# A decoder step whose prologue runs in another order: constants, Silu, conditioning blocks and weight transposes are moved

## What was changed

GpSimd makes all constants first and issues its loads (gate triangles, state rows, layer vectors) only after the second conditioning row was copied out. ScalarE loads x ahead of the vectors, and does Silu ahead of the vector loads; the gate weight load and the router weight load are issued later. TensorE does conditioning block 0 ahead of the x transposes, and the vector transposes behind them; conditioning block 1 follows the sum of squares. The transposes of gate weights and pooling buffers are moved out of the prologue, into the first projection ahead of its second and third weight block (`weights_tr`, `weights_in`); the small `gs` transposes of both layers go together, the buffers have a bank of their own. The vectors land in `pst` instead of `hf`.

```diff
@@ -248,7 +248,7 @@
     xrow = x[:].rearrange("p a b -> p (a b)")
     y0 = [htok[:, b, :] for b in range(NBLK)]
     y1 = [hrow[:, 0:D], hrow[:, D:2 * D], xrow[:, 0:D]]
-    vrow = hrow[0:NV, 2 * D:2 * D + DEPTH * P].rearrange("p (a b) -> p a b", b=P)
+    vrow = pst[0:NV, 0:DEPTH * P].rearrange("p (a b) -> p a b", b=P)
     NEWROWS = NS_TOK + BUF
     sps = hrow[:, 0:H * NEWROWS].rearrange("p (h t) -> p h t", t=NEWROWS)
     iota_i = rstd[:, 0:P].bitcast(I32)
@@ -491,19 +491,9 @@
         step(g.memset(ident[:], 0.0))
         step(g.affine_select(out=ident[:], in_=ident[:], compare_op=ALU.not_equal, fill=1.0, base=0,
                              pattern=[[-1, P]], channel_multiplier=1))
-        step(g.memset(ones[:], 1.0))
-        step(g.memset(gs_raw, 0.0))
-        g.memset(eps[:], EPS).then_inc(const, 1)
-
-        for b in range(NSEQ):
-            for l in range(DEPTH):
-                gp.dma_start(gs_raw[b * TS:(b + 1) * TS, l * H:(l + 1) * H, NS_TOK + b * TS:NS_TOK + (b + 1) * TS],
-                             d['sgu_w'][l, :, 0:TS, 0:TS].rearrange("h t s -> t h s")).then_inc(aux_in, 16)
-        gp.dma_start(buf_raw[0:NSEQ * BUF], d['state_pool'].rearrange("l b r c -> (b r) l c")).then_inc(aux_in, 16)
-        load_layer(0)
-
-        for l in range(DEPTH):
-            gp.dma_start(o[3][l, :, 0:BUF - TS, :], d['state_pool'][l, :, TS:BUF, :]).then_inc(stored, 16)
+        g.memset(ones[:], 1.0)
+        step(g.memset(eps[:], EPS))
+        g.nop().then_inc(const, 1)
         g.affine_select(out=below[:], in_=ones[:], compare_op=ALU.is_gt, fill=0.0, base=0,
                         pattern=[[1, P]], channel_multiplier=-1)
         step(g.iota(iota_i[:], pattern=[[1, P]], base=0, channel_multiplier=0))
@@ -513,8 +503,19 @@
         g.memset(pp[:, :, 0:PADP], 0.0)
         g.memset(logit[:], 0.0).then_inc(zeroed, 1)
         g.memset(idx_now[:], 0).then_inc(y_free, 1)
-
-        gp.wait_ge(prep_cp, 4)
+        step(g.memset(gs_raw, 0.0))
+
+        gp.wait_ge(row_out, 2)
+        for b in range(NSEQ):
+            for l in range(DEPTH):
+                gp.dma_start(gs_raw[b * TS:(b + 1) * TS, l * H:(l + 1) * H, NS_TOK + b * TS:NS_TOK + (b + 1) * TS],
+                             d['sgu_w'][l, :, 0:TS, 0:TS].rearrange("h t s -> t h s")).then_inc(aux_in, 16)
+        gp.dma_start(buf_raw[0:NSEQ * BUF], d['state_pool'].rearrange("l b r c -> (b r) l c")).then_inc(aux_in, 16)
+        load_layer(0)
+
+        for l in range(DEPTH):
+            gp.dma_start(o[3][l, :, 0:BUF - TS, :], d['state_pool'][l, :, TS:BUF, :]).then_inc(stored, 16)
+        gp.wait_ge(prep_cp, 6)
         step(g.affine_select(out=gw[:], in_=gw[:], compare_op=ALU.is_ge, fill=0.0, base=0,
                              pattern=[[0, DEPTH * H], [1, P]], channel_multiplier=-1))
         g.affine_select(out=gs[:], in_=gs[:], compare_op=ALU.is_ge, fill=0.0, base=P - NS_TOK,
@@ -613,19 +614,17 @@
 
         act.dma_start(crow[0:1, :], d['c_prompt']).then_inc(c_in, 16)
         act.dma_start(crow[1:ROWS, :], d['c_sample']).then_inc(c_in, 16)
+        for b in range(2):
+            act.dma_start(xtok[:, b, :], d['x_prompt'][0, b * P:(b + 1) * P, :]).then_inc(x_in, 16)
+        act.dma_start(xtok[0:NS_TOK, 2, :], d['x_sample'].rearrange("b t d -> (b t) d")).then_inc(x_in, 16)
+        act.wait_ge(c_in, 16 * N_C)
+        a.activation(cs_row[:], crow[:], ACT.Silu).then_inc(act_c, 1)
         for r, name in ((R_N1, 'norm1_g'), (R_N2, 'norm2_g'), (R_ADAB, 'ada_b'), (R_PS, 'pool_scale'),
                         (R_AG, 'branch_a_g'), (R_BG, 'branch_b_g')):
             n = d[name].shape[1] // P
             act.dma_start(vrow[r:r + n], d[name].rearrange("l (j p) -> j l p", p=P)).then_inc(vec_in, 16)
         for l in range(DEPTH):
             act.dma_start(vrow[R_FG:R_FG + KD, l, :], d['final_g'].rearrange("(j p) -> j p", p=P)).then_inc(vec_in, 16)
-        for b in range(2):
-            act.dma_start(xtok[:, b, :], d['x_prompt'][0, b * P:(b + 1) * P, :]).then_inc(x_in, 16)
-        act.dma_start(xtok[0:NS_TOK, 2, :], d['x_sample'].rearrange("b t d -> (b t) d")).then_inc(x_in, 16)
-        act.dma_start(gw_raw, d['sgu_w'].rearrange("l h t s -> t (l h) s")).then_inc(gw_in, 16)
-        act.dma_start(rw[:], d['router_w'][0].rearrange("(k p) e -> p k e", p=P)).then_inc(rw_in, 16)
-        act.wait_ge(c_in, 16 * N_C)
-        a.activation(cs_row[:], crow[:], ACT.Silu).then_inc(act_c, 1)
 
         def ada(l, c):
 
@@ -745,10 +744,13 @@
             norm_affine(l, which)
 
 
+        ada(*FIRST_MOD[0])
         act.wait_ge(zeroed, 1)
         norm_std(0, 0)
-        for key in FIRST_MOD:
-            ada(*key)
+        ada(*FIRST_MOD[1])
+        act.dma_start(gw_raw, d['sgu_w'].rearrange("l h t s -> t (l h) s")).then_inc(gw_in, 16)
+        ada(*FIRST_MOD[2])
+        ada(*FIRST_MOD[3])
         hi_to(S_IN[0] + 1)
         norm_affine(0, 0)
         project_in(0)
@@ -772,6 +774,7 @@
         ffn_silu(s0 + 2)
         hi_to(s0 + 6)
         ffn_hi(s0 + 4, 1)
+        act.dma_start(rw[:], d['router_w'][0].rearrange("(k p) e -> p k e", p=P)).then_inc(rw_in, 16)
         u1, s1 = U_FFN + 4, S_FFN + 4
         with act.Fori(1, NSTEP - 1) as s:
             t = s - 1
@@ -927,30 +930,31 @@
         ve.wait_ge(const, 1)
         v.tensor_reduce(fold[:], ident[:].rearrange("p (q c) -> p c q", q=KB)[:, 0:ROWS, :], AX.X,
                         ALU.add).then_inc(fold_ready, 1)
-        ve.wait_ge(prep_tr, 1)
-        ve.wait_ge(c_zero, 1)
-        v.tensor_copy(cT[:, :, 0:ROWS],
-                      ps[:, 0, 0:KD * ROWS].rearrange("p (k r) -> p k r", r=ROWS)).then_inc(prep_cp, 1)
-        ve.wait_ge(prep_tr, 2)
-        v.tensor_copy(vec[:], ps[:, 1, 0:DEPTH * NV].rearrange("p (l n) -> p l n", n=NV)).then_inc(prep_cp, 1)
-        for k in range(KD):
-            ve.wait_ge(prep_tr, 3 + k)
-            v.tensor_copy(x[:, k, :], ps[:, 2 + k % 2, 0:T]).then_inc(x_cp, 1)
-        for l in range(DEPTH):
-            ve.wait_ge(prep_tr, 11 + l)
-            v.tensor_copy(gw[:, l], ps[:, 4, :].rearrange("p (h t) -> p h t", t=P))
-            v.tensor_copy(gs[:, l], ps[:, 5, 0:H * NS_TOK].rearrange("p (h t) -> p h t", t=NS_TOK)
-                          ).then_inc(prep_cp, 1)
-        for l in range(DEPTH):
-            ve.wait_ge(prep_tr, 13 + l)
-            v.tensor_copy(sp_[:, l, :, :, 0:BUF],
-                          ps[:, 4, 0:H * NSEQ * BUF].rearrange("p (g b r) -> p g b r", g=H, r=BUF)).then_inc(prep_cp, 1)
-        ve.wait_ge(const, 1)
         ve.wait_ge(zeroed, 1)
         for gi, w in enumerate(WIN):
             ins = v.tensor_scalar(first[:, gi, :], iota[:, 0:PADP], 1.0, float(w), ALU.add, ALU.min)
         step(ins)
         step(v.reciprocal(rcnt[:], first[:]))
+        ve.wait_ge(prep_tr, 1)
+        ve.wait_ge(c_zero, 1)
+        v.tensor_copy(cT[:, :, 0:ROWS],
+                      ps[:, 0, 0:KD * ROWS].rearrange("p (k r) -> p k r", r=ROWS)).then_inc(prep_cp, 1)
+        for k in range(KD):
+            ve.wait_ge(prep_tr, 2 + k)
+            v.tensor_copy(x[:, k, :], ps[:, 2 + k % 2, 0:T]).then_inc(x_cp, 1)
+        ve.wait_ge(prep_tr, 10)
+        v.tensor_copy(vec[:], ps[:, 1, 0:DEPTH * NV].rearrange("p (l n) -> p l n", n=NV)).then_inc(prep_cp, 1)
+
+        def weights_in(l):
+
+            ve.wait_ge(prep_tr, 11 + 2 * l)
+            ins = v.tensor_copy(gw[:, l], ps[:, 4, :].rearrange("p (h t) -> p h t", t=P))
+            if l == 0:
+                ins = v.tensor_copy(gs[:], ps[:, 5, :].rearrange("p (l h t) -> p l h t", l=DEPTH, t=NS_TOK))
+            ins.then_inc(prep_cp, 1)
+            ve.wait_ge(prep_tr, 12 + 2 * l)
+            v.tensor_copy(sp_[:, l, :, :, 0:BUF],
+                          ps[:, 6, 0:H * NSEQ * BUF].rearrange("p (g b r) -> p g b r", g=H, r=BUF)).then_inc(prep_cp, 1)
 
         def ada_add(l, c):
 
@@ -1022,7 +1026,12 @@
 
         def project_in(l):
             s, f = S_IN[l], IN_MOD[l]
+            if l == 0:
+                lo_to(s + 2)
+                weights_in(0)
             lo_to(s + 3)
+            if l == 0:
+                weights_in(1)
             ada_add(*f[0])
             lo_to(s + 4)
             ada_add(*f[1])
@@ -1391,20 +1400,6 @@
         for k in range(KD):
             ins = t_.transpose(ps[:, 0, k * ROWS:(k + 1) * ROWS], cs_row[:, k * P:(k + 1) * P], ident[0:ROWS, 0:ROWS])
         ins.then_inc(prep_tr, 1)
-        pe.wait_ge(vec_in, 16 * N_VEC)
-        for l in range(DEPTH):
-            ins = t_.transpose(ps[:, 1, l * NV:(l + 1) * NV], vrow[:, l, :], ident[0:NV, 0:NV])
-        ins.then_inc(prep_tr, 1)
-        pe.wait_ge(x_in, 16 * N_X)
-        for k in range(KD):
-            if k >= 2:
-                pe.wait_ge(x_cp, k - 1)
-            for b in range(NBLK):
-                n = BLK[b]
-                ins = t_.transpose(ps[:, 2 + k % 2, b * P:b * P + n], xtok[0:n, b, k * P:(k + 1) * P],
-                                   ident[0:n, 0:n])
-            ins.then_inc(prep_tr, 1)
-
```

(61 more changed lines are left out.)

## The program it belongs to

```python
mod = silu(c) @ ada_w[l] + ada_b[l]                 # 9 rows of conditioning, 1024 -> 6144, 12 blocks of 512 columns
sh1, sc1, gt1, sh2, sc2, gt2 = split(mod, 6)
h = rmsnorm(x, norm1_g[l]) * (1 + sc1) + sh1        # x is 320 x 1024
z = h @ w_in[l]                                     # 1024 -> 1536: u, v, p
u, v_raw, p = gelu(z[:, :512]), gelu(z[:, 512:1024]), z[:, 1024:]
v = head_layernorm(v_raw)
ya = u * (einsum('hts,bnshd->bnthd', tril(sgu_w[l]), v) + sgu_b[l])
yb = pool_mix(state_pool[l], p)                     # windows of 2, 4, 8, 16 over [buffer rows | p]
x = x + gt1 * (concat(rmsnorm(ya), rmsnorm(yb)) @ w_out[l])
x = x + gt2 * ffn(...)      # layer 0: dense SwiGLU; layer 1: top-2 of 8 experts, SwiGLU with 3 x 3584 x 1024 weights each
```

## The kernel as it stood

| | |
|---|---|
| time, median of 3 runs | 1710.59 us (1708.94 to 1711.78) |
| the profiled execution's own time | 1712.62 us |
| its span in the trace | 1710.9 us |
| busy in the span: TensorE / VectorE / ScalarE / GpSimd | 1595.4 / 1188.3 / 962.4 / 63.6 us |
| TensorE's share of the chain that ended last | 91% |
| mean granted TensorE clock | 0.952 |

### Its profile

The page is one execution under the profiler, slowest core; times in us unless marked ns, Lnnn a source line. Parts: engine busy times, 40 slices in busy tenths (PEclk is TensorE's granted clock), DMA queues, the critical chain, the costliest instruction groups (busy, mean ns, idle before and its releaser), DMA issues.

```text
span 1710.9 us, 22253 instructions
## 1 busy us (share of the span) xinstructions
PE 1595.4 (93%) x8280; PEld 1351.8 (79%) x8280; DVE 1188.3 (69%) x965; ACT 962.4 (56%) x717; POOL 63.6 (4%) x106
## 2 busy tenths in 40 slices
PE   4799899999996999699999999999999999999992
PEld 2476679999996778678888888888888888888881
DVE  1445354444455364588888888888888889888886
ACT  1233243333333332477777777777777777777774
POOL 3001000000000010000000000000000000000001
PEclk9697899999998989699999999999999999999996
DMA  7677555444441663389999999999999999999993
GB/s 232 219 282 266 197 204 190 148 148 150 154 152 59 240 240 147 105 320 362 367 399 380 367 395 372 384 382 378 389 372 368 393 376 373 392 371 378 390 376 108
DMA packets 245799, 492.97 MB, mean 288 GB/s; under 512 B 9839, under 2 KB 11031, under 8 KB 245750
## 3 DMA queue, kind: packets, MB, share of 16 engines
q1 hardware_dynamic: 236912, 471.10, 75.2%
q0 software_dynamic: 6160, 19.42, 3.3%
q10 hardware_dynamic: 2694, 1.99, 0.4%
HBM read 482.46 MB, written 10.25 MB: 288 GB/s over the span
## 4 chain that ended last, share of the span: by engine, by line
PE 91%; DVE 5%; issue 1%; ACT 1%; POOL 1%; DMA 0%; POOLq 0%; ACTq 0%; DVEq 0%
PE ps L1384 19%; PE ps L1386 19%; PE ps L1385 18%; PE ps L1620 4%; PE ps L1622 4%; PE ps L1621 4%; PE ps L1417 2%; PE ps L1632 2%; PE ps L1631 2%; PE ps L1630 2%; PE ps L1446 2%; PE ps L1757 1%; PE ps L1514 1%; PE ps L1596 1%; PE ps L1515 1%
## 5 line engine op out<-in xcount | busy, mean ns | idle before, releaser
L918 DVE TENSOR_TENSOR w_lo<-raw,w_hi 128x2048 fp32r<-128x2048 f32 x368 | 841.0, 2291 | 183.8 <-ACT w_hi L606 182.3
L606 ACT ACTIVATE w_hi<-raw 128x2048 fp32r<-128x2048 f32 x368 | 704.8, 1917 | 250.6 <-PE ps L1386 161.5
L1384 PE MATMUL ps<-w_hi,split 128*128 128x512 f32 x1392 | 548.2, 394 | 2.5 <-DVE split L1303 2.5
L1386 PE MATMUL ps<-w_hi,split 128*128 128x512 f32 x1392 | 542.4, 390 | 0.0
L1385 PE MATMUL ps<-w_lo,split 128*128 128x512 f32 x1392 | 542.3, 390 | 0.0
L1384 PEld LDWEIGHTS ps<-w_hi,split 128*128 128x128 f32 x1392 | 261.4, 188 | 61.5 <-issue 6.1
L1386 PEld LDWEIGHTS ps<-w_hi,split 128*128 128x128 f32 x1392 | 261.2, 188 | 55.0
L1385 PEld LDWEIGHTS ps<-w_lo,split 128*128 128x128 f32 x1392 | 261.5, 188 | 52.3
L1620 PE MATMUL ps<-split,w_hi 128*128 128x320 f32 x448 | 139.2, 311 | 1.1 <-DVE mod L958 1.1
L1621 PE MATMUL ps<-split,w_hi 128*128 128x320 f32 x448 | 139.1, 310 | 0.0
L1622 PE MATMUL ps<-split,w_lo 128*128 128x320 f32 x448 | 139.0, 310 | 0.0
(11 more groups left out here) (259 smaller groups left out, 1423.1 us busy)
## 6 DMA issues: line engine op xcount, KB each, us to landing
raw<-in_moe_w SPq DMA_DIRECT2D x338, 1024.0 KB, 7.2
raw<-in_ada_w SPq DMA_DIRECT2D x48, 1024.0 KB, 6.2
raw<-in_ffn_w SPq DMA_DIRECT2D x42, 1024.0 KB, 5.0
raw<-in_w_in SPq DMA_DIRECT2D x12, 1024.0 KB, 8.8
raw<-in_w_out SPq DMA_DIRECT2D x8, 1024.0 KB, 6.9
item_rows<-plain POOLq DMA_DIRECT2D x12, 512.0 KB, 7.3
plain<-in_x_prompt ACTq DMA_DIRECT2D x2, 512.0 KB, 8.4
tok_rows<-plain POOLq DMA_DIRECT2D x2, 512.0 KB, 2.9
```

Of the source, the lines that this page charges most:

```text
L606: a.activation(w_hi[:, (s0 + j) % SPL], raw[:, (u0 + j) % RAW], ACT.Copy).then_inc(hi_ready, 1)
L918: v.tensor_tensor(w_lo[:, (s0 + j) % SPL], raw[:, (u0 + j) % RAW], w_hi[:, (s0 + j) % SPL].bitcast(F32), ALU.subtract).then_inc(lo_ready, 1)
L1384: t_.matmul(out, a_hi, b_hi, start=first_, stop=False)
L1386: return t_.matmul(out, a_lo, b_hi, start=False, stop=last_)
```

## Timing with the edit

Change in run time: -1.4%.

The changed kernel took 1686.58 us (1686.33 to 1687.32), the kernel before 1709.76 us beside it: a ratio of 0.9861, 95% interval 0.9845 to 0.9876, 23.2 us less. The profiled execution took 1686.33 us, its span is 1684.7 us, the mean granted clock 0.958. The profiled execution of before (1712.62 us) was one of its slower ones, so that the spans differ by more, 26.2 us.

The account below looks back on a forecast made before the run. TensorE was taken as the bound from the first projection on, so its start counts: 22.4 us ahead of it plus 4 for the clock minus 5.5 returned, about 21 us less, gives 1689 us, range 1681 to 1698 us.

Parts of the forecast that it names:

- Constants behind DMA issues: Ahead of the first projection: with GpSimd's constants made first, the sum of squares follows x at once, minus 8.4 us.
- x loaded earlier: Ahead of the first projection: x loads before the vectors, so its transposes, at 16.6 us, start some 4 us earlier.
- The gate block out of the prologue: Prologue, 44.2 to 54.2 us: gate weight and buffer transposes with their copies go, minus 10.0 us.
- The clock: Part of 54.2 to 77.5 us ran at granted clock 0.50; earlier at 1.00, it saves an estimated 4 us.
- What comes back inside the projection: First projection: gate and buffer transposes return, TensorE paying some 5.5 us; their VectorE copies should be hidden.
- Late loads, the way to about 1715 us: Second weight block: GpSimd's late loads stall TensorE over 21 us; given little room, 0.03 for slower by over 0.2%.

## Review

### Why the prediction was right, and where its terms missed

The main cause of the 23.2 us is the start of the first projection. TensorE has no idle time of note from there through the projection, and it starts at 49.79 us instead of 77.52 us, 27.7 us earlier. From the second conditioning block inside the projection on 25.7 us of that are left, and the spans of the two profiled executions differ by 26.2 us at the end. Two orders on in-order engines make up nearly all of the earlier start: the kernel before with only GpSimd's constants put first started the projection 8.0 us earlier, with only the gate and buffer transposes moved 16.9 us earlier, with both 24.3 us earlier. In time the two together gave 16.1 us, of the 23.2 us of the whole change. The rest of the change moved the start by 3.4 us more; that it is worth the other 7 us of time is not shown.

- **Constants behind DMA issues, forecast 8.4 us: right.** With the constants first alone the sum of squares started at 24.56 us instead of 32.38 us, the projection 8.0 us earlier, and the kernel took 1700.29 us against 1710.02 us. The last memset was 0.1 us of work; it stood behind GpSimd's DMA issues, which lasted from 3.25 to 29.90 us.
- **x loaded earlier, forecast 4 us: about the right size, by another step.** x did land earlier, at about 13.3 us instead of 16.5 us. The step "the transposes should start some 4 us earlier" failed all the same: they start at 15.67 us instead of 16.61 us, 0.9 us, because conditioning block 0 now stands ahead of them on TensorE and waited 2.64 us for its weights. What is won is that this block no longer stands behind the sum of squares, where it took 2.6 us: together 3.6 us. With ScalarE's new list but TensorE's old one the transposes waited for the vectors, and the projection started no earlier than without (54.45 us against 53.19 us). That the sum comes to nearly 4 us is in part luck.
- **The gate block out of the prologue, forecast 10.0 us: right.** In the whole change it took 10.0 us out ahead of the first folding of a conditioning row; moved alone, 9.6 us. The prediction named VectorE's reciprocal and scaling as held up, and put no time to it. In the kernel before, TensorE waited only 1.40 us for them, since its own work ran at a granted clock of 0.50; with filler matmuls (of no use, put into its idle gaps to keep the clock up) it waited 3.93 us. In the kernel after it still waits 1.86 us there, since only one conditioning block is left between the sum of squares and this wait. So nothing of the 27.7 us is a shorter wait for VectorE, though the block in its old place would have held up a faster TensorE for longer.
- **The clock, forecast 4 us: right, somewhat too small at the start of the projection, not shown in the time.** From the first folding to the projection it took 23.3 us before and takes 18.7 us after, 4.6 us less. The foldings and conditioning blocks in it took 14.8 us and take 9.7 us, 5.1 us less, against 0.5 us more of the wait for VectorE. The granted clock was 0.50 there before; after, it was 0.83 from 30 to 40 us and 0.67 from 40 to 50 us. The filler matmuls, put into the kernel before, took off the same 5.1 us. In whole times that kernel showed no gain that can be told from none (a ratio of 0.9991, 0.9979 to 1.0002). The Trainium skill (TensorE: Matmul & The Clock Gate, Part 1) has the array at 1.2 GHz when cold and 2.4 GHz when warm. By that, the trace agrees: the projection's 320-column matmuls start every 0.266 us at 0.50 and every 0.147 us at 1.00.
- **What comes back inside the projection, forecast 5.5 us: 2.6 us.** The forecast's own terms, 8 x 0.46 and 2 x 1.1 us, add up to 5.9 us. The price was read from matmuls in another setting. Before, 128-row gate transposes alternated with 64-row ones, one pair each 0.46 us at a granted clock of 1.00, and the buffers' ran at 0.50. After, four of one kind follow one another in 0.53 us and eight of the small kind in 0.64 us, and the buffers' run at full clock. The copies on VectorE were hidden, as forecast: TensorE's waits show none for them.
- **Late loads, the way to about 1715 us: it did not happen.** The state rows were issued at 47.3 us and took 7.8 us to land, so they were there by about 55 us; TensorE asked for them at 58.6 us. The margin was some 3 us. With the loads not held back the kernel took 1688.02 us.

The start was forecast near 51 us and came at 49.79 us: 22.4 us were forecast ahead of the first folding and 23.1 us came, of which 1.4 us are a sum of squares that took 5.9 us instead of 7.3 us, which nobody forecast. The total was forecast at 21 us less and came at 23.2 us less. By the traces alone it would have been 25.7 us, mainly because the returned work cost 2.9 us less than forecast; the profiled execution of the kernel before was 2.9 us slower than its median. The mechanism was right in the main; that the sum is this close is in part luck.

### What to carry to other kernels

In the prologue, look for the cheap instruction that stands behind slow ones in one engine's list: here a 0.1 us memset behind DMA issues cost 8 us. VectorE's copies of data that nobody needed yet held up the norm's reciprocal until 55.07 us, where it starts at 40.87 us with only the transposes moved; TensorE waited 1.40 us for it, and 3.93 us once its own work ran at a higher clock. Two delays that hide one another have to be taken away together. Moving work into a stretch where its engine is the bound is paid in full, but its price has to be read at the clock and in the grouping that it will have there (2.6 us against 10 us in the prologue, waits for copies included). An earlier load or activation is worth only what the consumer's own list lets it start: Silu 6 us earlier brought nothing until TensorE's list had work for it.

### What was not expected of the hardware

- Transposes of one shape in a row were faster than two shapes in turn, both at a granted clock of 1.00: before, 128-row and 64-row ones alternate, after, they come in groups (timelines; first the kernel before).

```profile
45.09 0.33 PE L1460 MATMUL ps<-ident,plain 128*128 128x128 f32 x1
45.34 0.27 PE L1461 MATMUL ps<-ident,plain 64*128 64x64 f32 x1
45.55 0.33 PE L1460 MATMUL ps<-ident,plain 128*128 128x128 f32 x1
```

A pair takes 0.46 us there; after the change four large ones take 0.53 us (58.60 to 59.13 us) and eight small ones 0.64 us (59.13 to 59.77 us), so that a pair costs 0.13 + 0.08 = 0.21 us. With filler matmuls ahead of them the mixed pairs still took 0.46 us each, so a slow clock is not the reason. Whether the shapes, the banks or what ran before makes the difference was not tried.
- A granted clock of 1.00 in the windows does not tell the pace of the first 40 us. The kernel after has 1.00 from 10 to 30 us, yet eight 512-column conditioning matmuls take 1.94 us at 13.80 us and sixteen take 1.93 us at 29.21 us. The 320-column sum of squares took 7.3 us before, 5.9 us after and 4.4 us behind filler matmuls, all at 1.00. What sets this pace no run shows.
- The whole time of one kernel varies with the granted clock far behind the change. The kernel before took from 1703.25 us (mean clock 0.958) to 1714.31 us (0.952) in one session, the kernel after only 1686.33 to 1687.32 us (0.957 to 0.958) in four executions. In the profiled execution with the constants first alone, the start of the projection gained 8.0 us and the span 12.1 us; from 100 to 200 us its granted clock was 0.88, where the kernel before had 0.83. So a start that moves by 5 us in a trace, as with the filler matmuls, need not show in the time.
